# One of a block's gate products rewritten from four plain quarters to seven half-wide products

## The diff under test

The fourth gate of the first pair (mixer C) takes the form with seven half-wide products. The lists of units are renumbered: the first three gates have 5 units each from `U_G0`, the fourth has 8 from `U_GS`, and the sums' counter starts with it. `gate_at` gives a gate's first unit and its number among those with sums.

On DVE the three sums that must be there before this gate's third and fourth unit can be prepared (`make_s3`, `make_s2`, `make_s1`) move into the third gate's part: the first ahead of the eviction of the third gate's first tile, the other two ahead of `lo(B + 7)` and so ahead of the eviction of its second tile. `tasks(33)` moves into the new fourth gate's part, behind `make_s4`. On ACT `tasks(32)` comes behind the third gate's part. On PE the wait for all of `tset` (`t_lo`) stands ahead of the fourth gate where it stood ahead of the fifth, and waits for the eviction of both tiles of the third gate come ahead of it. The host stores this gate's quarters in the order of the seven-product form.

```diff
@@ units
-U_G = U_G0 + 4 * 5
+U_GS = U_G0 + 3 * 5
+U_G = U_GS + SU + 1
...
-CS_G, CS_O = 0, 4 * (PAIRS - 1)
+CS_G, CS_O = 1, 4 * (PAIRS - 1) + 1
...
+def gate_at(jj, j):
+    if jj == 0:
+        return U_GS, 0
+    return U_G + GU * (jj - 1) + (SU + 1) * j, CS_G + 4 * (jj - 1) + j
...
-for b in BRANCHES:
-    plain_units((UW,) * 4 + ((2 * P,) if b == 2 else (UW,)))
+for _ in range(3):
+    plain_units((UW,) * 5)
+strassen_units(0)
+plain_units((2 * P,))
@@ ACT, end of the first gates
-            for j in range(4):
+            for j in range(3):
                 first_gate(j)
+            tasks(32)
...
+            gate(0, 3)
             for jj in range(1, PAIRS):
                 for j in range(4):
                     gate(jj, j)
@@ DVE, the first gates
-            for j in range(4):
+            for j in range(3):
                 B, k = U_G0 + 5 * j, 2 * (N_IN + j)
                 tasks(k)
                 lo(B + 4)
-                if j < 3:
-                    h_sums(3 * j)
-                else:
-                    make_s3(U_G, 0)
+                h_sums(3 * j)
                 lo(B + 5)
-                if j < 3:
-                    h_sums(3 * j + 1)
-                    h_t_low(3 * j)
+                h_sums(3 * j + 1)
+                h_t_low(3 * j)
+                if j == 2:
+                    make_s3(U_GS, 0)
                 dve.wait_ge(unit_done, DONE[B + 1])
...
                 lo(B + 6)
                 if j < 2:
                     h_sums(3 * j + 2)
-                if j < 3:
-                    h_t_low(3 * j + 1)
-                else:
-                    make_s2(U_G, 0)
-                    make_s1(U_G, 0)
+                h_t_low(3 * j + 1)
+                if j == 2:
+                    make_s2(U_GS, 0)
+                    make_s1(U_GS, 0)
                 lo(B + 7)
@@ DVE, gate(jj, j)
                 make_s4(u, cs)
                 if j == 0:
                     merged_low(jj - 1)
+                if jj == 0:
+                    tasks(33)
                 lo(u + 6)
@@ PE
-            for j in range(4):
+            for j in range(3):
...
+            def gate_stage(jj, j):
+                u, cs = gate_at(jj, j)
+                strassen(h, u, cs, cs == 0)
+                pe.wait_ge(lo_ready, u + SU + 1)
+                if jj == 0:
+                    pe.wait_ge(c_lo, 1)
+                pe.wait_ge(y_used, 2 * (4 * jj + j))
+                branch(u + SU, j, jj // 2)
...
             pe.wait_ge(t_lo, KP)
-            pair_stage(1, first=True)
-            for jj in range(2, PAIRS):
+            pe.wait_ge(evicted0, E_G + 3)
+            pe.wait_ge(evicted1, E_G + 3)
+            gate_stage(0, 3)
+            for jj in range(1, PAIRS):
                 pair_stage(jj)
@@ host
+    w_gate[0, 3] = w_gate[0, 3, STRASSEN_ORDER]
     w_gate[1:] = w_gate[1:, :, STRASSEN_ORDER]
```

More of the change, by code:

```diff
@@ L119 @@
     plain_units((UW,) * 4)
-for b in BRANCHES:
-    plain_units((UW,) * 4 + ((2 * P,) if b == 2 else (UW,)))
+for _ in range(3):
+    plain_units((UW,) * 5)
+assert len(UNIT_AT) == U_GS and BRANCHES[3] == 2
+strassen_units(0)
+plain_units((2 * P,))
 for jj in range(1, PAIRS):
     for j, b in enumerate(BRANCHES):
-        strassen_units(CS_G + 4 * (jj - 1) + j)
+        strassen_units(gate_at(jj, j)[1])
         plain_units((2 * P,) if b == 2 else (UW,))
@@ L794, in first_gate @@
                 hi(u + 5)
-                if j < 3:
-                    t_high(3 * j)
+                t_high(3 * j)
                 act.wait_ge(evicted0, E_G + j + 1)
                 nc.scalar.activation(sig0_0, sig0_0, ACT.Sigmoid, bias=vecs[:, col:col + 1]).then_inc(gate_open, 1)
-                if j < 3:
-                    t_high(3 * j + 1)
+                t_high(3 * j + 1)
                 tasks(k + 1)
@@ L826, in gate @@
             def gate(jj, j):
-                b, u, cs = BRANCHES[j], U_G + GU * (jj - 1) + (SU + 1) * j, CS_G + 4 * (jj - 1) + j
+                b, (u, cs) = BRANCHES[j], gate_at(jj, j)
                 col = V_BG + b * KT + 2 * jj
@@ L1569, in gate @@
             def gate(jj, j):
-                u, cs = U_G + GU * (jj - 1) + (SU + 1) * j, CS_G + 4 * (jj - 1) + j
+                u, cs = gate_at(jj, j)
                 following = (u + SU + 1, cs + 1) if cs + 1 < CS_O else None
@@ L2267, in _, with pair_stage @@
                 else:
-                    pe.wait_ge((b_lo, a_lo, c_lo)[j - 1], (NB, 1, 1)[j - 1])
+                    pe.wait_ge((b_lo, a_lo)[j - 1], (NB, 1)[j - 1])
                     pe.wait_ge(y_used, 2 * j)
                 branch(u + 4, j, 0)
-            def pair_stage(jj, first=False):
-                for j in range(4):
-                    u, cs = U_G + GU * (jj - 1) + (SU + 1) * j, CS_G + 4 * (jj - 1) + j
-                    strassen(h, u, cs, first and j == 0)
-                    pe.wait_ge(lo_ready, u + SU + 1)
-                    pe.wait_ge(y_used, 2 * (4 * jj + j))
-                    branch(u + SU, j, jj // 2)
+            def gate_stage(jj, j):
+                u, cs = gate_at(jj, j)
+                strassen(h, u, cs, cs == 0)
[4 more added lines that the diff above has]
+                branch(u + SU, j, jj // 2)
+            def pair_stage(jj):
+                for j in range(4):
+                    gate_stage(jj, j)
             pe.wait_ge(t_lo, KP)
-            pair_stage(1, first=True)
-            for jj in range(2, PAIRS):
+            pe.wait_ge(evicted0, E_G + 3)
+            pe.wait_ge(evicted1, E_G + 3)
+            gate_stage(0, 3)
+            for jj in range(1, PAIRS):
                 pair_stage(jj)
```

8 lines of the change are left out of this document (3 added, 5 removed).

## The program it belongs to

```python
merged = jax.nn.sigmoid(h @ w_gate[l, 0] + b_gate[l, 0]) * y_a
merged = merged + jax.nn.sigmoid(h @ w_gate[l, 1] + b_gate[l, 1]) * y_b
merged = merged + jax.nn.sigmoid(h @ w_gate[l, 2] + b_gate[l, 2]) * y_c
merged = merged + jax.nn.sigmoid(h @ w_gate[l, 3] + b_gate[l, 3]) * y_d
x = x + rms_norm(merged @ w_o[l], norm_mix_post[l])
```

## Where the time went without the edit

| | us |
|---|---|
| median of 3 runs (lowest to highest) | 2451.66 (2450.83 to 2452.64) |
| the profiled execution's own time | 2452.05 |
| its span | 2450.2 |
| PE busy | 2430.8 |
| DVE busy | 2127.4 |
| ACT busy | 1174.6 |
| POOL busy | 118.5 |

### Profiler output for the unedited kernel

How to read it: one execution, slowest core, us unless ns; L and a number is a source line. 1 busy time by engine, 2 the same in 40 slices (tenths; PEclk the granted TensorE clock), 3 DMA queues, 4 the chain that set the end, 5 groups by cost and what they waited for, 6 DMA issues and landing times.

```text
span 2450.2 us, 45714 instructions
## 1 busy us (share of the span) xinstructions
PE 2430.8 (99%) x19390; PEld 1897.1 (77%) x19390; DVE 2127.4 (87%) x2296; ACT 1174.6 (48%) x1408; POOL 118.5 (5%) x93
## 2 busy tenths in 40 slices
PE   9999999999999999999999999999999999999998
PEld 4444445888888888858648888888888888888887
DVE  7998788788888888798898999999999998777776
ACT  5235334444444444456564555555555554444443
POOL 1000020000000000012310000000000000000011
PEclk9999999999999999999999999999999999999999
DMA  6221223233323323343343333333333346433436
GB/s 260 103 104 69 96 79 104 100 119 114 117 104 116 120 99 122 116 168 138 106 145 112 128 126 132 130 125 131 131 126 129 132 156 252 142 119 121 132 117 250
DMA packets 97208, 317.91 MB, mean 130 GB/s; under 512 B 9504, under 2 KB 26272, under 8 KB 95648
## 3 DMA queue, kind: packets, MB, share of 16 engines
q1 hardware_dynamic: 97056, 315.81, 37.4%
HBM read 292.18 MB, written 23.59 MB: 129 GB/s over the span
## 4 chain that ended last, share of the span: by engine, by line
PE 82%; DVE 13%; issue 3%; ACT 1%; DMA 1%; POOL 0%; DVEq 0%; SPq 0%; ACTq 0%; POOLq 0%
PE psum L1985 16%; PE psum L1987 16%; PE psum L1986 16%; PE psum L1978 5%; PE psum L1979 5%; PE psum L1980 5%; PE psum L2323 5%; PE psum L2324 5%; PE psum L2325 5%; DVE region_f L1359 3%; DVE wq L1119 2%; ACT wq L631 1%; DVE region_f L1678 1%; DVE region_t L1126 1%; DVE stage L1142 0%
## 5 line engine op out<-in xcount | busy, mean ns | idle before, releaser
L1119 DVE SCALAR_TENSOR_TENSOR wq<-stage,wq 128x1024 f16<-128x1024 f32 (+1 forms) x758 | 902.4, 1200 | 232.2 <-ACT wq L631 227.5
L631 ACT ACTIVATE wq<-stage 128x1024 f16<-128x1024 f32 (+1 forms) x758 | 776.6, 1030 | 678.3 <-DVE stage L1142 276.9
L1987 PE MATMUL psum<-region_t,wq 128*128 128x256 f16 x2368 | 645.5, 273 | 0.0
L1986 PE MATMUL psum<-region_t,wq 128*128 128x256 f16 x2368 | 645.5, 273 | 0.0
L1985 PE MATMUL psum<-region_t,wq 128*128 128x256 f16 x2368 | 645.5, 273 | 0.0
L1985 PE MATMUL psum<-region_f,wq 128*128 128x256 f16 x1776 | 484.1, 273 | 1.7 <-DVE work L1157 1.5
L1987 PE MATMUL psum<-region_f,wq 128*128 128x256 f16 x1776 | 484.1, 273 | 0.0
L1986 PE MATMUL psum<-region_f,wq 128*128 128x256 f16 x1776 | 484.1, 273 | 0.0
L1978 PE MATMUL psum<-region_f,wq 128*128 128x512 f16 x720 | 273.4, 380 | 1.2 <-DVE wq L1119 1.2
L1980 PE MATMUL psum<-region_f,wq 128*128 128x512 f16 x720 | 273.2, 379 | 0.0
L1979 PE MATMUL psum<-region_f,wq 128*128 128x512 f16 x720 | 273.2, 379 | 0.0
(11 more groups left out here) (265 smaller groups left out, 3011.3 us busy)
## 6 DMA issues: line engine op xcount, KB each, us to landing
stage<-w_ffn_in_chunks SPq DMA_DIRECT2D x176, 512.0 KB, 3.9
stage<-w_gate_chunks SPq DMA_DIRECT2D x128, 512.0 KB, 3.8
stage<-w_ffn_out_chunks SPq DMA_DIRECT2D x64, 448.0 KB, 3.7
stage<-w_in_chunks SPq DMA_DIRECT2D x52, 512.0 KB, 5.6
stage<-w_o_chunks SPq DMA_DIRECT2D x32, 512.0 KB, 4.3
stage<-w_ffn_out_chunks SPq DMA_DIRECT2D x32, 512.0 KB, 3.9
stage<-w_branch_chunks SPq DMA_DIRECT2D x24, 512.0 KB, 3.4
t_spill<-region_f SPq DMA_DIRECT2D x22, 512.0 KB, 3.2
```

What stands on the lines that cost most here:

```text
L631: nc.scalar.activation(dst, stage[:, SLOT[q], 0:UNIT_W[u]], ACT.Copy, scale=WSCALE).then_inc(hi_ready, 1)
L1119: V.scalar_tensor_tensor(out=slot[:, 1, 0:w], in0=stage[:, SLOT[q], 0:w], scalar=WSCALE, in1=slot[:, 0, 0:w], op0=ALU.mult, op1=ALU.subtra ...
L1986: mm(to, w[:, 0, w_at:w_at + P], x[:, 1, :], start=False, stop=False, skip_group_check=True)
L1987: return mm(to, w[:, 1, w_at:w_at + P], x[:, 0, :], start=False, stop=stop, skip_group_check=True)
```

## Measured

Run time stayed within half a per cent, up by 0.25%.

The changed kernel takes 2457.97 us (median of 9 runs, 2457.69 to 2458.67) against 2451.66 (9 runs, 2450.83 to 2452.64). The ratio is 1.0025, with a 95% interval of 1.0015 to 1.0035. It is slower, by 6.3 us where 5.7 were forecast. The changed kernel gave the same time twice; the kernel before differed by 0.6, well within the interval.

What follows compares the result with a forecast made beforehand. PE was taken to bound the kernel, busy 2430.8 of 2450.2 us. 6.5 (wait) + 1.7 (clock) - 2.4 (matmuls) - 0.1 (shorter wait) = +5.7 us, forecast 2457.4 us; 8-in-10 range 2455.4 to 2459.1.

Steps and rivals of the forecast that it cites:

- The wait (6.5): Ahead of the new fourth gate PE idles 6.5 us, from 383.7 to 390.2, until DVE's eviction of the second tile.
- The clock (1.7): After that wait PE's first matmuls run at the lower clock, costing 1.7 us; range 0 to 3.4.
- The matmuls (-2.4): The fourth gate with mixer C's projection takes 19.64 us on PE in place of 22.02, 2.38 less.
- the shorter wait behind (-0.1): In the gate after the fourth, PE's wait for L1157 falls from 0.30 to 0.20 us.
- Edits at nothing: DVE's later low parts and merge, `tasks(33)`, `tasks(32)` and the later transfers were each costed at 0 us.
- The covers: Time to spare before PE needs each zero-cost edit's result, such as 4 us for the fifth unit's low part.
- the cover of `tasks(33)`: In the fourth gate it adds 2.28 us to DVE; 1.5 us of cover before PE's seventh product were called enough.
- The sum: Wait 6.5 plus clock 1.7 less matmuls 2.4 less shorter wait 0.1 gives +5.7 us.
- the earlier trace rows: Before the change, after a 1.97 us PE wait from 1211.90, eleven matmuls took 4.07 us, not 2.37: price 1.7.

Runs made afterwards that it cites:

- e11_s3_moved: The changed kernel with `make_s3` alone moved behind `tasks(31)`, where DVE idled 1.48 us for ACT; 2456.82 us.
- e10_evict_first: The changed kernel with the eviction of the third gate's second tile ahead of `make_s2`, `make_s1` and the third unit's low part on DVE; 2454.60 us.
- e4_before_waits: The kernel before, plain fourth gate, with only PE's three waits (all of `tset`, both evictions of the third gate) put ahead of that gate; 2456.27 us.
- r_after: The changed kernel itself, unaltered, run again beside other experiments on one chip; 2457.90 us against 2452.22 for the kernel before.
- e5_fill28: The changed kernel with 28 small filling matmuls on PE ahead of its three waits before the fourth gate; 2455.80 us.
- e3_full: The changed kernel with waits, sums and copies on PE, DVE and ACT reordered so that PE need not wait for them; 2452.25 us.
- e7_split: `e3_full` with mixer C's low part on DVE cut in four, three quarters moved into the second pair's second and third gate; 2450.54 us.

## Review

### Why the prediction was right

**The wait (6.5).** It was right by the steps. The profiled executions show 6.46 and 6.47, released by the eviction. Its parts were taken out one at a time: 1.14 for `make_s3` (`e11_s3_moved`: 6.47 to 5.33), 3.5 for the two sums and the low part behind them (`e10_evict_first`: 6.47 to 2.94), and 2.9 that were there without any sum (`e4_before_waits`: 2.89). These add up to 7.6, because the low part of the third unit (1.14) is in two of them: it stood ahead of the eviction before the change too, and `e10_evict_first` moved it behind. Counted once, they are 6.4 of the 6.5.

**The clock (1.7).** The mechanism was right and the size is one that varies. In the profiled execution it was 1.3. In that of `r_after` the matmuls were 0.21 apart from 390.02 to 393.6, and the gate took 21.37 us, 1.7 more than the 19.64. In that of `e11_s3_moved`, after a wait of 5.33, the gate took 21.71 (388.81 to 410.52), so 2.1 more. `e5_fill28` recovers 1.9 of the time. The mean granted clock of all 20 executions of the changed kernel is 0.996 to 0.998, and that of the 93 of the kernel before in the three groups 0.998 to 1.000, which fits a fall in each of the 20. The rule of the Trainium skill ("TensorE: Matmul & The Clock Gate", "What's actually happening"), that the throttled state is the default and the monitor runs on its own time, agrees with 1.3 and 1.7 for the same wait, and with 2.89 and 2.94 of idle time, one with a fall and one without.

**The matmuls (-2.4) and the shorter wait behind (-0.1).** 20.95 less the 1.3 of slow clock is 19.64 again, and 0.19 took the place of 0.30.

**Edits at nothing.** The covers held, in the order in which they stood. That is a statement on this kernel alone: the cover of `tasks(33)` came from PE being late. In `e3_full`, where PE is not, taking three quarters of it away gave 1.8 us (`e7_split`).

**The rest.** The sum gave 5.7. `r_after` has 5.7, the first measurement 6.3, and the difference is in the kernel before (2451.66 and 2452.22), not in the changed one (2457.97 and 2457.90). In the profiled execution of the first measurement the second pair starts 4.98 us later than before (410.72 against 405.74), which is 5.5 to 5.6 with the 0.5 to 0.6 by which it ran ahead. Its span is 6.0 longer. Of the 1.0 us behind that place, 0.8 lies behind PE's last wait for the SwiGLU's input, at 1235.19 before and 1240.45 after. From there to the end it takes 1215.0 and 1215.8 us. That stretch is the same work in all kernels and takes 1215.0 to 1216.6 in the 14 profiled executions. It is longest where PE waits longest for the low parts of weights in the second product of the SwiGLU network: 1.3 us before, 1.8 in the changed kernel, 2.5 in `e7_split`. The forecast had left this wait out, and it moves single executions by as much as a us.

**What I read too firmly.** I took the price of a fall of the clock from the earlier trace rows. In the execution after, the same wait of 1.97 us brings no slow matmuls, and PE then waits 1.55 for DVE where it did not wait before. The next wait behind it is the last line, and the same one of the kernel before follows it:

```profile
1219.12 0.39 PE L1989 MATMUL psum<-region_f 128*128 128x512 f16 x1 [1.97 <-DVE region_f L1689]
1219.35 0.38 PE L1990 MATMUL psum<-region_f 128*128 128x512 f16 x1
...
1226.02 0.39 PE L1989 MATMUL psum<-region_f 128*128 128x512 f16 x1 [1.55 <-DVE region_f L1689]
...
1240.45 0.39 PE L1989 MATMUL psum<-region_f 128*128 128x512 f16 x1 [1.30 <-DVE region_f L1689]
```

```profile
1235.19 0.39 PE L1978 MATMUL psum<-region_f 128*128 128x512 f16 x1 [1.30 <-DVE region_f L1678]
```

From the restart to that wait it took 1240.45 - 1219.12 = 21.33 us at full clock, and 1235.19 - 1213.87 = 21.32 with the slow matmuls. The same stretch takes 21.3 in all 14 profiled executions, of which 6 have slow matmuls in it and 8 the wait of 1.55. So the 1.7 us of slow matmuls in those rows were no lost time in that place, since DVE sets the pace there. As the duration of a slow stretch the number was sound, and it became a loss at the fourth gate because there PE sets the pace. That the forecast came out so near was luck in part: I had not asked which engine was the bound where I read the price, and at the gate the price was 1.3, 1.7 and 2.1 in three executions.

### What to carry to other kernels

A form that saves time on the bounding engine also moves due times. Look at how late the helping engine is at the place where its work becomes due for the first time: 2.9 us of lateness were invisible until a wait was put there, and work ahead of that wait counted in full. Put a wait ahead of the instruction that needs it and not ahead of the stage, and order the helper's work by what PE asks for next. Afterwards look one stage further, because what is hidden here may come out there: of 2.4 us saved, 2.4 came back in the next gate until DVE had less to do. And read what a slow clock costs only where PE is the bound: 1.7 us of slow matmuls cost nothing where DVE was.

### What the hardware showed that I had not expected

An idle time of PE of 2.9 us brought the clock down in one execution and left it at 1.00 in another, and one of 1.97 was followed by a fall in 6 of 14. After 5.3 and 6.5 us it was down in all three profiled executions, and after 6.5 us the slow matmuls lasted 2.8 and 3.7 us. Filling the idle time with matmuls whose result nobody reads took 1.9 us off the kernel.

A 32-bit matmul of 128 x 128 took 0.223 us at full clock and has two records in the trace, which is easy to misread as two matmuls of 0.112.
